# Reordering the conversion, key-norm and decay work around the key, receptance and value projections of a two-block fp32 kernel

**Profiler page.** One profiled execution on the slowest core, in us unless ns is written; L12 is line 12 of the kernel. 1 busy time (PEld: TensorE's weight loads), 2 busy tenths in 40 slices (PEclk: granted clock), 3 DMA queues, 4 the chain that ended last, 5 costly groups with the idle time before them and its releaser, 6 DMA issues.

```text
span 2300.6 us, 36608 instructions
## 1 busy us (share of the span) xinstructions
PE 2042.0 (89%) x15556; PEld 1565.7 (68%) x15556; DVE 790.5 (34%) x1217; ACT 807.9 (35%) x1051; POOL 770.6 (33%) x644
## 2 busy tenths in 40 slices
PE   5997966669999999988997699999999999969897
PEld 3666765635788888865575377888887886748664
DVE  5575433324322220024457542222101133252333
ACT  6774232232334332133225434343212413242232
POOL 3352322210434443433320033433443523224430
PEclk8998999985999999999997799999999999989999
DMA  4121000020233333312110022333222211112110
GB/s 149 55 67 42 3 4 4 4 68 1 74 95 96 101 91 101 100 64 73 55 55 1 0 74 73 93 96 103 97 87 91 92 56 55 37 60 92 56 55 37
DMA packets 190706, 147.09 MB, mean 64 GB/s; under 512 B 6888, under 2 KB 188351, under 8 KB 190576
## 3 DMA queue, kind: packets, MB, share of 16 engines
q1 hardware_dynamic: 190576, 145.18, 20.7%
HBM read 143.06 MB, written 2.10 MB: 63 GB/s over the span
## 4 chain that ended last, share of the span: by engine, by line
PE 77%; DVE 8%; ACT 6%; issue 5%; POOL 2%; DMA 1%; SPq 0%; ACTq 0%; DVEq 0%
PE psum L2312 20%; PE psum L2314 19%; PE psum L2313 19%; PE psum L2475 4%; POOL w_lo L1027 2%; DVE X_lo L1685 2%; ACT w_hi L1148 1%; PE psum L2388 1%; PE psum L2318 1%; PE psum L2737 1%; DVE col L2087 1%; PE psum L2700 1%; PE psum L2710 1%; PE psum L2725 1%; PE psum L2894 1%
## 5 line engine op out<-in xcount | busy, mean ns | idle before, releaser
L1027 POOL TENSOR_TENSOR w_lo<-weight_raw,w_hi 128x256 fp32r<-128x256 f32 (+5 forms) x588 | 699.1, 1220 | 1301.8 <-ACT w_hi L1148 1301.6
L2312 PE MATMUL psum<-X_hi,w_hi 128*128 128x512 f32 x1528 | 628.3, 411 | 53.0 <-DVE X_lo L1685 33.4
L2314 PE MATMUL psum<-X_hi,w_lo 128*128 128x512 f32 x1528 | 605.0, 396 | 0.0
L2313 PE MATMUL psum<-X_lo,w_hi 128*128 128x512 f32 x1528 | 604.7, 396 | 0.0
L2312 PEld LDWEIGHTS psum<-X_hi,w_hi 128*128 128x128 f32 x1528 | 292.6, 191 | 158.6 <-issue 82.2
L1148 ACT ACTIVATE w_hi<-weight_raw 128x2048 fp32r<-128x2048 f32 (+2 forms) x134 | 249.6, 1863 | 370.8 <-PE psum L2314 359.4
L2313 PEld LDWEIGHTS psum<-X_lo,w_hi 128*128 128x128 f32 x1528 | 293.0, 192 | 64.4 <-issue 6.7
L2314 PEld LDWEIGHTS psum<-X_hi,w_lo 128*128 128x128 f32 x1528 | 292.4, 191 | 63.7
L1734 DVE TENSOR_TENSOR sgate<-rt,psum 128x512 f32<-128x512 f32 x44 | 30.2, 687 | 320.4 <-PE psum L2314 320.4
L2312 PE MATMUL psum<-hb_hi,w_hi 128*128 128x512 f32 x352 | 136.9, 389 | 0.0
L2313 PE MATMUL psum<-hb_lo,w_hi 128*128 128x512 f32 x352 | 136.9, 389 | 0.0
(11 more groups left out here) (447 smaller groups left out, 2606.6 us busy)
## 6 DMA issues: line engine op xcount, KB each, us to landing
weight_raw<-in_ffn_w_gu SPq DMA_DIRECT2D x88, 512.0 KB, 4.8
weight_raw<-in_l_w_in SPq DMA_DIRECT2D x45, 512.0 KB, 4.7
weight_raw<-in_ffn_w_down SPq DMA_DIRECT2D x40, 512.0 KB, 3.6
weight_raw<-in_kv_w SPq DMA_DIRECT2D x16, 512.0 KB, 4.4
weight_raw<-in_l_w_out SPq DMA_DIRECT2D x16, 512.0 KB, 4.1
weight_raw<-in_rw_w_k SPq DMA_DIRECT2D x8, 512.0 KB, 6.7
weight_raw<-in_rw_w_r SPq DMA_DIRECT2D x8, 512.0 KB, 4.1
weight_raw<-in_rw_w_v SPq DMA_DIRECT2D x8, 512.0 KB, 4.0
```

The lines of the kernel that those rows point to most:

```text
L1027: ins = pool.tensor_tensor(l, r, h.bitcast(F32), ALU.subtract)
L2312: pe.matmul(ps, wh, xh, start=start, stop=False, skip_group_check=True)
L2313: pe.matmul(ps, wh, xl, start=False, stop=False, skip_group_check=True)
L2314: return pe.matmul(ps, wl, xh, start=False, stop=stop, skip_group_check=True)
```

**Starting point.**

| | before |
|---|---|
| median of 3 | 2302.72 us (2293.12 to 2305.33) |
| profiled execution | 2302.72 us, span 2300.6 us |
| TensorE busy | 2042.0 us, 89% |
| VectorE / ScalarE / GpSimd busy | 790.5 / 807.9 / 770.6 us |
| granted TensorE clock, mean | 0.943 |
| chain that ended last | TensorE 77%, VectorE 8%, ScalarE 6%, issue 5%, GpSimd 2% |

**Reference program.**

```python
# rwkv7_time_mix, first layer; h is [1, 512, 1024], 16 heads of 64
hh = h_prev - h
xr, xw, xk, xv, xa, xg = (h + hh * mu[i] for i in range(6))
r = xr @ w_r
w = -softplus(-(w0 + tanh(xw @ w1) @ w2)) - 0.5
k = xk @ w_k
v = xv @ w_v
a = sigmoid(a0 + (xa @ a1) @ a2)
g = sigmoid(xg @ g1) @ g2
kk = heads(k * k_k)
kk = kk / maximum(sqrt(sum(kk * kk, axis=-1)), 1e-12)
k = k * (1 + (a - 1) * k_a)
decay = exp(-exp(heads(w)))
# then a scan over time with decay, k, v, r, -kk and kk * a; the output projection;
# a SwiGLU feed-forward (gate, up, down); and an attention block and two further layers
```

**Change tried.** The inverse key norm is worked out ahead of the value mix on ScalarE and VectorE, its broadcasts begin in the first value step, and the last two key tiles come ahead of the third receptance product. The first value slot's weight copy moves behind the norm. In the key stage the weight copies and key outputs move ahead of some of the ring's copies. The decay shift by one position, which was a shifted exponential with a memset of ones, becomes a subtraction on GpSimd (scan minus its input) and an unshifted exponential. In the feed-forward loops GpSimd's subtraction runs in eight pieces for each slot and not in one.

```diff
--- before.py
+++ after.py
@@ -263,8 +263,8 @@
 
 HEAD_SUM_AT = {("r", 0, 5): 0, ("r", 1, 0): 1, ("r", 1, 3): 2, ("r", 1, 7): 3, ("r", 2, 2): 4, ("r", 2, 5): 5,
                ("r", 3, 1): 6, ("r", 3, 4): 7}
-HEAD_INV_AT = {("v", 1, 0): 0, ("v", 1, 2): 1, ("v", 1, 4): 2, ("v", 1, 6): 3, ("v", 2, 0): 4, ("v", 2, 2): 5,
-               ("v", 2, 4): 6, ("v", 2, 6): 7}
+HEAD_INV_AT = {("v", 0, 2): 0, ("v", 0, 4): 1, ("v", 0, 6): 2, ("v", 1, 0): 3, ("v", 1, 2): 4, ("v", 1, 4): 5,
+               ("v", 1, 6): 6, ("v", 2, 0): 7}
 
 
 ATT_AT = {9: (("root", 0),), 10: (("inv", 0),)}
@@ -742,7 +742,7 @@
         ring_xh, ring_xl, ring_used = sem("ring_xh"), sem("ring_xl"), sem("ring_used")
         h_ready, mix_half = sem("h_ready"), sem("mix_half")
         sq_k, sq_k_used = sem("sq_k"), sem("sq_k_used")
-        w_sum, w_exp = sem("w_sum"), sem("w_exp")
+        w_sum, w_before, w_exp = sem("w_sum"), sem("w_before"), sem("w_exp")
         k_gain, k_grow, r_decay = sem("k_gain"), sem("k_grow"), sem("r_decay")
         key_d, bon_d, bon_pe = sem("key_d"), sem("bon_d"), sem("bon_pe")
         rt_ready = sem("rt_ready")
@@ -1018,12 +1018,12 @@
                 ins.then_inc(pool_seq, 1)
                 pool.wait_ge(pool_seq, seq[0])
 
-            def low(n, dyn=0, cut=True):
+            def low(n, dyn=0):
 
                 pool.wait_ge(hi_ready, n + 1 + dyn)
                 parts = list(zip(regions(n, weight_raw[n % 2]), regions(n, w_hi[n % 2]), regions(n, w_lo[n % 2])))
                 for i, part in enumerate(parts):
-                    for r, h, l in zip(*(pieces(q) for q in part)) if cut else (part,):
+                    for r, h, l in zip(*(pieces(q) for q in part)):
                         ins = pool.tensor_tensor(l, r, h.bitcast(F32), ALU.subtract)
                     if i < len(parts) - 1:
                         link(ins)
@@ -1039,11 +1039,15 @@
                 n0 = PL.first_slot[f"gu{layer}"]
                 with pool.Fori(0, FT // 2) as i:
                     for j in range(2):
-                        low(n0 + j, 2 * i, cut=False)
+                        low(n0 + j, 2 * i)
                 n0 = PL.first_slot[f"dn{layer}"]
                 with pool.Fori(0, 2) as i:
                     for j in range(6):
-                        low(n0 + j, 6 * i, cut=False)
+                        low(n0 + j, 6 * i)
+
+            def before(k):
+                pool.wait_ge(w_sum, k + 1)
+                pool.tensor_tensor(u0[:, k, :], rf[:, k, :], u0[:, k, :], ALU.subtract).then_inc(w_before, 1)
 
             low(0)
             low(1)
@@ -1051,9 +1055,16 @@
                                            (second_raw[:, :], second_hi[:, :], second_lo[:, :]))):
                 pool.wait_ge(lora_hi, i + 1)
                 pool.tensor_tensor(l, r, h.bitcast(F32), ALU.subtract).then_inc(lora_lo, 1)
-            for n in range(2, 4):
+            for n in range(2, 5):
                 low(n)
-            for name in ("r", "g1", "v"):
+            for k in range(4):
+                before(k)
+            low(5)
+            for k in range(4, KT):
+                before(k)
+            low(6)
+            low(7)
+            for name in ("g1", "v"):
                 low_product(name)
 
             pool.wait_ge(kstep, step_end(PL.first["v"] + 3))
@@ -1331,10 +1342,8 @@
             def key_tile(k):
 
                 act.activation(sgf[:, k % 2, :], kf[:, k, :], ACT.Square, scale=pcol("rw_k_k", k)).then_inc(sq_k, 1)
-                act.wait_ge(w_sum, k + 1)
-                act.activation(u0[:, k, :].rearrange("p (n c) -> p n c", c=CH)[:, :, 1:CH],
-                               rf[:, k, :].rearrange("p (n c) -> p n c", c=CH)[:, :, 0:CH - 1], ACT.Exp,
-                               scale=-EXPW).then_inc(w_exp, 1)
+                act.wait_ge(w_before, k + 1)
+                act.activation(u0[:, k, :], u0[:, k, :], ACT.Exp, scale=-EXPW).then_inc(w_exp, 1)
                 if k >= 2:
                     act.wait_ge(key_d, 5 * (k - 2) + 5)
                 act.activation(mixk[k % 2][:, :], af[:, k, :], ACT.Identity, bias=oka[:, k:k + 1],
@@ -1349,20 +1358,19 @@
             lora_high(1)
             ring_first(0)
             ring_first(1)
-            for j in range(2):
-                ring_high(j)
             keys_out(0)
             high(2)
-            for j in range(2, 9):
+            for j in range(7):
                 ring_high(j)
             keys_out(1)
             high(3)
-            for j in range(9, 16):
+            for j in range(7, 15):
                 ring_high(j)
                 if j == 10:
                     low_rank(0, ACT.Tanh)
             keys_out(2)
             high(4)
+            ring_high(15)
             low_rank(1, ACT.Copy)
             mix_high(1, MU_R, lambda k: sigmoids(25 + k))
             keys_out(3)
@@ -1374,14 +1382,13 @@
                         act.wait_ge(sq_k_used, k - 1)
                     key_tile(k)
             mix_high(2, MU_G)
-            high(9)
             wait_done(act, ("ksq",))
             act.activation(sgf[0:16, 0, :], psum[0:16, 4, :], ACT.Sqrt).then_inc(job_a, 1)
-            mix_high(3, MU_V)
             act.wait_ge(kn_f, 1)
-            act.wait_ge(key_d, 5 * KT)
             act.activation(kn_hi[:, :], sgf[0:16, 0, :], ACT.Copy).then_inc(kn_h, 1)
             s = PL.first["g1"]
+            next_slot(s)
+            mix_high(3, MU_V)
             act.wait_ge(kn_l, 1)
             act.wait_ge(kstep, step_end(s))
             b = step_banks(s)
@@ -1860,8 +1867,7 @@
 
             def decay(k):
                 wait_job(dve, ("second", k if k < 2 else 2 * KT - 1))
-                link(dve.tensor_tensor_scan(rf[:, k, :], keep[:, :], u0[:, k, :], 0.0, ALU.mult, ALU.add))
-                dve.memset(u0[:, k, 0:S:CH], 1.0).then_inc(w_sum, 1)
+                dve.tensor_tensor_scan(rf[:, k, :], keep[:, :], u0[:, k, :], 0.0, ALU.mult, ALU.add).then_inc(w_sum, 1)
 
             split(0, mixed(0, MU_K))
             for j in range(2 * KT):
@@ -1894,18 +1900,18 @@
             for k in range(3, 6):
                 keys(k)
             receptance(1)
+            keys(6)
+            keys(7)
             receptance(2)
             split(2, mixed(2, MU_G))
-            receptance(3)
             wait_job(dve, ("ksq",))
             kn = sgf[0:16, 0, :]
             link(dve.tensor_scalar(kn, kn, 1e-12, None, ALU.max))
             dve.reciprocal(kn, kn).then_inc(kn_f, 1)
-            split(3, mixed(3, MU_V))
-            keys(6)
-            keys(7)
             dve.wait_ge(kn_h, 1)
             dve.tensor_tensor(kn_lo[:, :], kn, kn_hi[:, :].bitcast(F32), ALU.subtract).then_inc(kn_l, 1)
+            receptance(3)
+            split(3, mixed(3, MU_V))
             for k in range(KT):
                 key_norm(k)
             rn = xf[0:16, 1, :]
```

**Estimate beforehand.** TensorE was taken to bound the attention-mixing front only between waits. Value stage -9, key stage +9, receptance stage +2 and lower clock +2 gave +4 us, so 2307 us, range 2294 to 2319.

**After the run.** The kernel now needs 1.5% more time.

The changed kernel took 2334.89 us (median of 4, 2331.75 to 2338.73) against 2303.49 us (median of 4, one execution more than in the table before). The ratio of the medians is 1.0136; the estimate over the executions is 1.0148, with a 95% interval of 1.012 to 1.0176. It is slower by 31.4 us by the medians. The profiled execution took 2339.69 us, 4.8 us more than the median of its kernel, so differences of spans come out somewhat larger than those of medians.

A forecast was written before the change was run, and what follows sets the result against it.

The forecast's parts named there:

- The feed-forward loops: Two feed-forward loops: low-part subtraction in eight pieces takes about 0.9 us more, which goes into GpSimd's slack: 0 us.
- The key stage: Key stage: ring copies behind weight copies make TensorE wait 4.4, about 3 and 2 us at three step starts: +9 us.
- The receptance stage: Receptance stage: eight GpSimd subtractions, four ahead of an already slow slot, with VectorE slowed beside them: about +2 us.
- The value stage: Value stage: about 6 us new wait before the first step, little before the second; ends about 9 us earlier.
- The clock: After the new stops of TensorE: a lower clock costs 2 us.
- The strongest way to the other side: Early waits are absorbed by later ones TensorE already has, the 14 us wait goes wholly: near 2291 us; no chance given.

**Why the prediction was wrong.**

The forecast was 2307 us, within half a per cent of before, range 2294 to 2319. The kernel took 2334.89 us against 2303.49 us. The main cause is a term that was set to zero: cut in eight pieces, GpSimd's subtraction for a weight slot takes 1.0 us longer, and in every second step of the up loops (the feed-forward loops over the gate and up slots) TensorE has to wait for it. That is 20 of the 31 us.

**The feed-forward loops: forecast 0, measured +19.9 us. This is the step that failed.** The same 20 steps went from 219.0 to 229.1 us in the first up loop and from 219.3 to 229.1 us in the second. The forecast saw GpSimd idle for 4.86 us ahead of a 4.61 us subtraction and let another 0.9 us go into that idle time. But idle time ahead of an instruction says how long its engine waited for its input, not how early its result was. The result's slack is read at the reader. In the kernel before, the row with 4.86 us belongs to the slots that had 1.6 us of room (low part done at 710.11 us, step begun at 711.71). The slots between them showed more idle time, 7.97 us, and had no room: the low part ended at 700.64 us and TensorE began the step that reads it at 700.69. The chain of that step begins when TensorE ends a step and runs over VectorE, ScalarE's Silu and Copy, a table load of 1.28 us, the weight copy of 1.92 us and GpSimd's 4.60 us; TensorE's one step in between is as long. The pieces made the last link 5.59 us, and TensorE idled 0.97 us every second step, 20 times in all. With the subtraction whole again and the rest of the change kept, the kernel took 2317.14 us, and the span fell from 2337.7 to 2317.2 us. In the kernel before, cutting only the slots of the parity without the table load left ten pairs of steps at 218.9 us against 219.0; cutting only the others made them 229.0 us against 219.3. The page ScalarE: Activation LUTs of the Trainium skill, in its section What ACT_TABLE_LOAD costs, gives about 1283 ns for a load; the 1.28 us of the trace agree. It adds about 1380 ns of drain for a switch; in this trace the weight copy began 0.01 us behind the load (692.75 + 1.28 = 694.03, then 694.04), so none is seen. Without the load those slots would have had about 1.3 us of room, an estimate from these rows, and the 0.99 us would have fitted.

**The key stage: forecast +9 us of waits, with 2 us more for the clock in all; measured +14.3 us.** The stage runs from TensorE's first key product to the last key output and took 80.7 us before. The mechanism was right and the size of the waits nearly so. Key outputs and weight copies were put ahead of the ring's copies on ScalarE, so the low-rank product that stands first in each of three steps came late; TensorE waited 3.5, 5.1 and 4.4 us for it. In the third and fourth step it had idled 1.6 and 3.9 us before, which the new waits took over, so the new idling is 3.5, 3.5 and 0.9 us, 7.8 us in all; forecast were 4.4, 3 and 2. With ScalarE's old order alone put back the stage was 11.2 us shorter, the span 10.6 us and the median 6.0 us. What was too small is the clock: the same 292 products kept TensorE busy 81.6 us instead of 75.1, 6.5 us more, at a mean granted clock of 0.87 instead of 0.95.

**The receptance stage: forecast +2 us, measured +5.5 us.** The stage runs from there to the copy of the g1 slot and took 40.7 us before. The cause named was right: GpSimd's subtractions ahead of a weight slot. Two of them took 2.1 us each beside VectorE's scans, and TensorE idled 4.5 us for the slot instead of 1.4; its clock then fell too (0.93 instead of 1.00 over the stage, 2.4 us more busy time). With the decay work put back as before, the stage took 40.8 us, as before the change. The GPSIMD Engine Reference of the Trainium skill, under its key points, says that the engine shares its SBUF interfaces with VectorE and contends with VectorE instructions that have two SBUF inputs; the trace agrees, with a slot's eight pieces at 10.6 us beside such work and 5.6 us in the up loops. This was so before the change as well, where that slot's pieces took 10.6 us too.

**The value stage: forecast -9 us, measured -6.4 us.** The stage ends when GpSimd clears the scan's state and took 98.1 us before. The 14.0 us wait for the second value slot did go, and the second step did follow the first without one. But the first slot's wait, forecast at about 6 us, was 11.5 us. That slot's weight copy stands behind the norm, the norm behind the g1 mix, and the mix began later, since VectorE did two key tiles first; then the pieces took 6.9 us beside VectorE. In the kernel before, this reordering alone gave a ratio of 0.9979 (0.9961 to 0.9998).

**The clock, forecast 2 us in all, is the term that was too small besides the loops.** The forecast's waits add up to +2 us over the three stages; idling grew by 7.8 + 3.1 - 4.9 = 6.0 us. The products themselves took 6.5 + 2.4 - 1.5 = 7.4 us longer.

**The strongest way to the other side,** that later waits would absorb the early ones, didn't happen: in the profiles each stage's loss was still there at the end, and only waits inside the key stage were taken over.

The parts add up: 19.9 + 14.3 + 5.5 - 6.4 = 33.3 us by the stages, 31.4 us by the medians. Without the pieces the time lay inside the range (2317.14 us), though not by a right sum: the three stages made 13.4 us where the forecast had 4.

**What to carry to other kernels.**

Before letting a helper engine's work grow, read its slack at the consumer: the end of its instruction against the start of what reads it, for every parity of a double-buffered loop. Idle time ahead of the helper isn't slack when the helper itself is fed by a chain that began at the consumer's last step: here the slots behind 7.97 us of idling had none, and those behind 4.86 us had 1.6 us. And in an engine with a fixed order, a copy that the next step's first product needs belongs ahead of the copies that are needed a step later; the three stops of 3.5 to 5.1 us in the key stage here came with 6.5 us of slower products.

**What was not expected of the hardware.**

After stops of 4.4 and 5.1 us TensorE's granted clock was at its lower level (0.50, so 1.2 GHz) over the 4 us in which it went on. After the same work with a partly idle stretch (6.45 us busy of 10) three kernels differed in how long the lower level lasted: over the following 10 us the granted clock was 0.83 in the kernel before, 0.66 with the key norm's order alone, and 0.51 with ScalarE's old order on top of the change, and the fourth key step took 32.4, 33.9 and 35.5 us. A fourth kernel, with pieces for one parity only, had 0.83 and 32.4 us, as before. The change to the key norm's order acts only behind this stretch. So up to 3 us between kernels went with the clock here; what decides it stays open.

A 128x2048 subtraction on GpSimd, cut into eight of 128x256, took 5.59 us instead of 4.60, about 0.14 us for each further piece.
